# Depthwise convolution of a hybrid decoder block: 53 of 124 taps as products with diagonal matrices on TensorE, 71 on VectorE, none on GpSimd

## The chip, the cores and the metric

One core of a Trainium2 chip runs the whole kernel. The metric is the device time in microseconds; the kernel before took 1645.33 us in the median of three runs (1639.91 to 1645.91). Times of instructions come from one profiled execution, counted from the start of its span.

## The reference

One decoder layer over 512 tokens of width 1024. An input projection feeds two parallel halves: sparse attention (an indexer picks 128 keys per query; 8 heads of 64) and a Conformer convolution over 512 channels. Their outputs are joined, projected and added; then follow a mixture of 32 experts (top 4), a gated embedding and a last norm. What the change touches is the convolution:

```python
a, g = jnp.split(u + glu_b, 2, axis=-1)
h = a * jax.nn.sigmoid(g)
h = depthwise_conv(h, dw_w, kernel=31, causal) + dw_b
h = layer_norm(h, ln_g, ln_b)
return jax.nn.silu(h)
```

Each channel has 31 weights of its own; output token s sums weight k times the input of token s - 30 + k. With channels on partitions, 512 channels are four groups j of 128 and a tap is one operation over 128x512: 31 x 4 = 124 taps. All is float32; products of matrices are made from operands split into a rounded high part and a low remainder (fp32r), as high by high, high by low and low by high.

## The kernel before, in words

The work is written out by hand for each engine, with semaphores between them; there is no planner. In order of time: norm and transposes of x, the input projection, rotary embedding, indexer scores, selection of keys on VectorE, the projection of the convolution's inputs, then **the attention loop with the taps woven in**, the layer norm over channels, the output projection, routing, and a loop over 32 experts that takes most of the time.

The attention loop has 32 steps n, a head of a query tile t = n // 8 each; tile t sees t + 1 blocks of 128 keys. In a step:

- PE makes scores(n) (three fp32r products of 64 rows, L1400 to L1402), probs_transposed(n - 1) (L1459, one transpose for each block), values(n - 2) (L1468), and for some n attn_transposed (L1477). scores(n) waits for the logits of n - 2.
- VectorE adds the mask and takes the maximum (L1030, L1032), for n below 11 one round of selection for the last tile (L971, L972), for n = 8 the low part of a weight chunk (L885), then some taps, at some n a norm (L1010, L1013) and a split (L1020).
- ScalarE takes the exponential (L631), copies the transposed probabilities out of PSUM (L619), at n = 6 the high part of a chunk (hi1(10)), then makes products of taps (L608).
- GpSimd adds these products to the sums (L442).

Of the 124 taps, VectorE does groups j = 0 and 1 in one operation each (L999 for k = 0, L1002 for the others; two sums are taken in turn, each tap waits for the last one of its group). Groups 2 and 3 take two: ScalarE multiplies the padded input hpad by the weight into one of two buffers (L608; L604 for k = 0), GpSimd adds (L442). TAP_SHARES and PRODUCT_SHARES say how many a tile gets, and share() spreads them over its 8 heads. TAP_SHARES counts pairs of taps.

The loop is preceded by the GLU on VectorE (L990), and followed by the layer norm: PE sums over channels with a matrix of ones (L1513), VectorE subtracts the mean (L1049), ScalarE squares, PE sums again (L1520), while PE also runs the output projection (L1341 to L1345). b_up's addition and a memset on GpSimd wait for the last tap. SP's loads of expert weights wait for lo_done and, one of them, for the last score (s_done). TENSOR_SCALAR at L974 ends a selection.

Of the kernel before, what the change touches and what calls it, by code (L numbers as in the profile page):

```python
# [14 lines left out]
P = 128  # L15
# [30 lines left out]

DVE_J, POOL_J = (0, 1), (2, 3)
PRODUCT_SHARES = (10, 16, 18, 16)
TAP_SHARES = (0, 6, 12, 13)
PRODUCTS = [(k, j) for k in range(TAPS) for j in POOL_J]  # L50
ROPED = (4, 5, 6, 7, 0, 1, 2, 3)
# [8 lines left out]
def share(shares, n):  # L60

    t, hh = n // HEADS, n % HEADS
    return shares[t] * (hh + 1) // HEADS - shares[t] * hh // HEADS


def build(nc, x, p, w_in, w_out, g_mix, g_ffn, conv_glu_b, conv_dw_w, conv_dw_b, conv_ln_g, conv_ln_b,
# [3 lines left out]
    with ctx:  # L70
        def sb(name, shape, dt=F32, stack=ctx):
            return stack.enter_context(nc.sbuf_tensor(name, shape, dt))
# [26 lines left out]
        with ExitStack() as s1:  # L99

            tq = sb("tq", [P, 4, 4, SEQ], F32R, s1)
            reg_a = sb("reg_a", [P, 4224], F32, s1)
            r_hi = sb("r_hi", [P, NK, SEQ], F32R, s1)
            tmp = sb("tmp", [P, 2, 1024], F32, s1)
            rl = sb("rl", [P, 4, 512], F32, s1)
            lg = sb("lg", [P, 2, 512], F32, s1)
            uv = sb("uv", [P, NT, 68], F32, s1)
            work = sb("work", [P, 1152], F32, s1)
            mx = sb("mx", [P, 3, 32], F32, s1)
            m8 = sb("m8", [P, 8], F32, s1)  # L110
            attn = sb("attn", [P, 512], F32, s1)
            stage = sb("stage", [P, 128], F32, s1)
            stage2 = sb("stage2", [20, 128], F32, s1)
            wr = sb("wr", [P, NK, NE], F32, s1)
            prod1 = sb("prod1", [P, SEQ], F32, s1)
# [4 lines left out]
        prod = [pos[:, :, :].rearrange("p t n -> p (t n)"), prod1[:, :]]  # L120

# [9 lines left out]

        PADW = 30 + SEQ
        hpad = reg_a[:, 0:4 * PADW].rearrange("p (j n) -> p j n", j=NJ)
# [10 lines left out]
        xr_hi = r_hi[:, 0:4, :].rearrange("p a n -> p (a n)").rearrange("p (b k n) -> p b k n", b=2, k=NK)  # L144
        xr_lo = r_hi[:, 4:8, :].rearrange("p a n -> p (a n)").rearrange("p (b k n) -> p b k n", b=2, k=NK)

        with ExitStack() as s1b:
# [35 lines left out]
        with ExitStack() as s3:  # L183
# [30 lines left out]
        dve_seq = sem("dve_seq")  # L214
        ptap_done, prod_done, conv_done, rest_done, rlo_done, wr2_hi, wr2_lo, xr_done = (sem(n) for n in (
            "ptap_done", "prod_done", "conv_done", "rest_done", "rlo_done", "wr2_hi", "wr2_lo", "xr_done"))
        sq_done, ms_done, rs_done, xn_done = sem("sq_done"), sem("ms_done"), sem("rs_done"), sem("xn_done")
# [204 lines left out]
        def _(pool):  # L422
# [12 lines left out]

            for m in range(len(PRODUCTS)):
                k, j = PRODUCTS[m]
                if k > 0:
                    wait(prod_done, m + 1)
                    if m >= 2 * len(POOL_J):  # L440
                        wait(ptap_done, m - 2 * len(POOL_J) + 1)
                    nc.gpsimd.tensor_tensor(acc[:, j, :], acc[:, j, :], prod[m % 2], ALU.add).then_inc(ptap_done, 1)  # L442
            wait(ptap_done, (TAPS - 1) * len(POOL_J))
            wait(pv_done, 4 * HEADS)
            nc.gpsimd.memset(bup[64:P, :].bitcast(F32), 0.0).then_inc(bz_done, 1)


            wait(ptap_done, (TAPS - 1) * len(POOL_J))
            wait(s_bup, 32)
# [67 lines left out]
        def _(act):  # L517
# [73 lines left out]
            hi1(9)  # L591
            turn = iter(range(len(PRODUCTS)))

            def products(count):

                for _ in range(count):
                    m = next(turn, None)
                    if m is None:
                        return
                    k, j = PRODUCTS[m]  # L600
                    w = par[:, k * NJ + j:k * NJ + j + 1]
                    if k == 0:
                        act.wait_ge(glu_done, j + 1)
                        i = nc.scalar.activation(acc[:, j, :], hpad[:, j, 0:SEQ], ACT.Identity, bias=par[:, 132 + j:133 + j], scale=w)  # L604
                    else:
                        if m >= len(POOL_J) + 2:
                            act.wait_ge(ptap_done, m - len(POOL_J) - 1)
                        i = nc.scalar.activation(prod[m % 2], hpad[:, j, k:k + SEQ], ACT.Copy, scale=w)  # L608
                    i.then_inc(prod_done, 1)

            products(2)


# [12 lines left out]
            for n in range(32):  # L626
                kk = (n // HEADS + 1) * P
                act.wait_ge(lg_done, n + 1)
                if n >= 2:
                    act.wait_ge(pt_done, n - 1)  # L630
                nc.scalar.activation(probs[:, n % 2, 0:kk], lg[:, n % 2, 0:kk], ACT.Exp, bias=mx[:, 1, n:n + 1],  # L631
                                     scale=HD ** -0.5, accum_out=mx[:, 2, n:n + 1]).then_inc(exp_done, 1)
                if n >= 1:
                    pt_copy(n - 1)
                if n == 6:
                    hi1(10)
                products(share(PRODUCT_SHARES, n))
                if n % HEADS == 4 and n > HEADS:
                    attn_hi(n // HEADS - 1)
            pt_copy(31)  # L640
            products(len(PRODUCTS))
            attn_hi(NT - 1)

# [216 lines left out]
        def _(dve):  # L860
# [104 lines left out]
            dve.wait_ge(rtp_done, 8)  # L965
            V.memset(hpad[:, :, 0:30], 0.0)

# [16 lines left out]
            for j in range(NJ):  # L984
                if j < NJ - 1:
                    dve.wait_ge(conv_done, j + 1)
                else:
                    dve.wait_ge(used, 8)
                dve.wait_ge(glu_sig, j + 1)
                V.scalar_tensor_tensor(out=hpad[:, j, 30:30 + SEQ], in0=ps[:, 4 + j, :], scalar=par[:, 124 + j:125 + j],  # L990
                                       in1=sg[:, j, :], op0=ALU.add, op1=ALU.mult).then_inc(glu_done, 1)

            def tap(k):

                for j in DVE_J:
                    w = par[:, k * NJ + j:k * NJ + j + 1]
                    if k == 0:
                        dve.wait_ge(glu_done, j + 1)
                        i = V.tensor_scalar(acc[:, j, :], hpad[:, j, 0:SEQ], w, par[:, 132 + j:133 + j], ALU.mult, ALU.add)  # L999
                    else:  # L1000
                        dve.wait_ge(tap_done, (k - 1) * len(DVE_J) + j + 1)
                        i = V.scalar_tensor_tensor(out=acc[:, j, :], in0=hpad[:, j, k:k + SEQ], scalar=w, in1=acc[:, j, :],  # L1002
                                                   op0=ALU.mult, op1=ALU.add)
                    i.then_inc(tap_done, 1)

# [16 lines left out]

            taps = iter(range(TAPS))
            for n in range(32):
# [310 lines left out]
        def _(pe):  # L1335
# [136 lines left out]
            def attn_transposed(t):  # L1472
# [5 lines left out]
                i.then_inc(atp_done, 1)  # L1478

            pe.wait_ge(glu_sig, NJ)  # L1480
            for n in range(32):
# [27 lines left out]

            pe.wait_ge(tap_done, TAPS * len(DVE_J))  # L1510
            pe.wait_ge(ptap_done, (TAPS - 1) * len(POOL_J))
            for j in range(NJ):
# [265 lines left out]
```

## Time and profile before

| | |
|---|---|
| median of the runs | 1645.33 us |
| the profiled execution | 1645.1 us, span 1643.3 us |
| busy share of the span | PE 93%, DVE 85%, ACT 64%, POOL 24% |
| granted clock of TensorE, mean | 0.929 of full |
| VectorE taps (L1002) | 60 operations, 74.9 us, mean 1300 ns |

Engines: PE is TensorE, DVE VectorE, ACT ScalarE, POOL GpSimd, SP the queue of loads. L1002 is line 1002 of the kernel before. In a row of a group the number after the bar is its busy time in us and the mean of one in ns, after the second bar the idle time of the engine ahead of them. In a window the first number is its length. The granted clock is a share of 2.4 GHz; it has two levels, 1.00 and 0.50. Busy times of PE overlap, since products are pipelined; the distance between starts is the cost of one.

### The profile page before, as it was taken

Reading aid. Unit: us, or ns where it says so; the run is one execution under the profiler, and the core shown is the slowest. Engines: PE = TensorE matmul, PEld = TensorE weight load, DVE = VectorE, ACT = ScalarE, POOL = GpSimd, SP = SyncE. Lnnn points to the kernel's source line nnn. Section 1 sums busy time; section 2 is a strip of 40 time slices with the busy share of each in tenths; the row PEclk is TensorE's granted clock in tenths of the full one; section 3 lists DMA queues with packets and bytes.
Section 4 is the critical chain, followed back from the end, with each engine's and each line's share of the span. In section 5 each row is a group of like instructions: output and inputs, shape, how many; then the busy total and the mean of one; then the engine's idle time right before and its main releaser. Section 6 shows DMA issues by size and latency. Waiting matters only on the chain.

```text
span 1643.3 us, 20668 instructions
## 1 busy us (share of the span) xinstructions
PE 1531.0 (93%) x6832; PEld 1247.3 (76%) x6832; DVE 1392.7 (85%) x1321; ACT 1053.6 (64%) x902; POOL 397.9 (24%) x322
## 2 busy tenths in 40 slices
PE   6796779978999999999999999999999999999786
PEld 5675566767888888888888888888888888888575
DVE  4499995767999999899999998999999989999565
ACT  4234553435777777777777777777777777777444
POOL 0034874011222222222222222222222222220000
PEclk8987556959999999999999999999999999999788
DMA  6111000237999999999999999999999999999551
GB/s 241 52 60 54 16 0 20 106 142 272 353 362 357 359 344 356 355 362 358 367 354 355 353 366 352 363 364 360 360 357 350 361 366 360 366 367 361 204 200 52
DMA packets 93284, 456.38 MB, mean 278 GB/s; under 512 B 13224, under 2 KB 13880, under 8 KB 60408
## 3 DMA queue, kind: packets, MB, share of 16 engines
q1 hardware_dynamic: 83664, 438.19, 71.1%
q0 software_dynamic: 9216, 16.80, 2.7%
q10 hardware_dynamic: 360, 0.86, 0.2%
q8 instruction: 21, 0.34, 0.1%
q14 instruction: 23, 0.19, 0.0%
HBM read 451.60 MB, written 20.97 MB: 288 GB/s over the span
## 4 chain that ended last, share of the span: by engine, by line
PE 80%; DVE 14%; issue 2%; ACT 2%; DMA 1%; SPq 0%; ACTq 0%; DVEq 0%
PE ps L1341 24%; PE ps L1343 24%; PE ps L1345 24%; DVE reg_a L1002 3%; PE ps L1636 2%; DVE work L972 2%; PE ps L1591 2%; PE ps L1598 2%; DVE m L971 1%; DVE w_lo L885 1%; DVE h L1285 1%; PE ps L1584 1%; DVE lg L1030 1%; DMA h<-in_x_dram 0%; ACT sq L810 0%
## 5 line engine op out<-in xcount | busy, mean ns | idle before, releaser
L885 DVE TENSOR_TENSOR w_lo<-raw_a,w_hi 128x2048 fp32r<-128x2048 f32 (+1 forms) x268 | 613.2, 2305 | 102.2 <-ACT w_hi L538 99.9
L538 ACT ACTIVATE w_hi<-raw_a 128x2048 fp32r<-128x2048 f32 (+1 forms) x272 | 519.9, 1918 | 169.8 <-PE ps L1345 167.2
L885 DVE TENSOR_TENSOR w_lo<-raw_b,w_hi 128x2048 fp32r<-128x2048 f32 x128 | 292.9, 2289 | 46.2 <-ACT w_hi L538 46.1
L1341 PE MATMUL ps<-w_hi,x_hi 128*128 128x512 f32 x1024 | 288.9, 404 | 2.5 <-DVE w_lo L885 2.5
L538 ACT ACTIVATE w_hi<-raw_b 128x2048 fp32r<-128x2048 f32 x128 | 245.3, 1917 | 65.2 <-PE ps L1345 65.2
L1343 PE MATMUL ps<-w_lo,x_hi 128*128 128x512 f32 x1024 | 280.0, 395 | 0.0
L1345 PE MATMUL ps<-w_hi,x_lo 128*128 128x512 f32 x1024 | 279.6, 395 | 0.0
L1343 PEld LDWEIGHTS ps<-w_lo,x_hi 128*128 128x128 f32 x1024 | 193.3, 189 | 45.7
L1345 PEld LDWEIGHTS ps<-w_hi,x_lo 128*128 128x128 f32 x1024 | 192.9, 188 | 45.1
L1341 PEld LDWEIGHTS ps<-w_hi,x_hi 128*128 128x128 f32 x1024 | 186.5, 190 | 39.9 <-DVE w_lo L885 2.9
L481 POOL DMA_INDIRECT xg<-xn_rows,gidx x32 | 73.5, 2296 | 423.2 <-issue 385.3
L1341 PE MATMUL ps<-w_hi,a_hi 128*128 128x512 f32 x512 | 161.6, 397 | 3.1 <-DVE a_lo L1192 3.1
L1343 PE MATMUL ps<-w_lo,a_hi 128*128 128x512 f32 x512 | 161.0, 396 | 0.0
L1345 PE MATMUL ps<-w_hi,a_lo 128*128 128x512 f32 x512 | 160.9, 396 | 0.0
L489 POOL CAST sel<-cst 128x128 fp32r (+1 forms) x32 | 44.4, 1387 | 426.6 <-PE ps L1345 426.6
L1341 PEld LDWEIGHTS ps<-w_hi,a_hi 128*128 128x128 f32 x512 | 96.9, 189 | 26.1 <-DVE a_lo L1192 3.4
L1343 PEld LDWEIGHTS ps<-w_lo,a_hi 128*128 128x128 f32 x512 | 96.7, 189 | 23.2
L1345 PEld LDWEIGHTS ps<-w_hi,a_lo 128*128 128x128 f32 x512 | 96.7, 189 | 22.9
L494 POOL DMA_INDIRECT y_rows<-y_sb,dsti x32 | 86.1, 2689 | 70.3 <-ACT y_sb L740 61.4
L1002 DVE SCALAR_TENSOR_TENSOR reg_a<-reg_a,par 128x512 f32<-128x512 f32 x60 | 74.9, 1300 | 0.0
L471 POOL TENSOR_SCALAR onehot<-cst,pos_e 128x128 fp32r<-128x128 f32 x124 | 72.9, 598 | 6.5 <-POOL pos_e L468 6.5
L752 ACT ACTIVATE x_hi<-ps 128x512 fp32r<-128x512 f32 x64 | 34.9, 596 | 46.4 <-PE ps L1591 46.4
(227 smaller groups left out, 1867.7 us busy)
## 6 DMA issues: line engine op xcount, KB each, us to landing
raw_a<-in_w_up_dram SPq DMA_DIRECT2D x192, 1024.0 KB, 6.8
raw_b<-in_w_up_dram SPq DMA_DIRECT2D x64, 1024.0 KB, 6.9
raw_b<-in_w_down_dram SPq DMA_DIRECT2D x64, 1024.0 KB, 7.1
raw_a<-in_w_down_dram SPq DMA_DIRECT2D x64, 1024.0 KB, 8.8
raw_a<-in_w_in_dram SPq DMA_DIRECT2D x4, 1024.0 KB, 5.3
raw_a<-in_w_out_dram SPq DMA_DIRECT2D x4, 1024.0 KB, 4.9
y_in<-y_rows SPq DMA_DIRECT2D x4, 1024.0 KB, 4.9
raw_a<-y_rows SPq DMA_DIRECT2D x4, 1024.0 KB, 4.9
```

Of the source, the lines that this page charges most:

```text
L471: i = nc.gpsimd.tensor_scalar(onehot[:, t, :], cst[:, IOTA:IOTA + P], pos_e[:, t:t + 1], None, ALU.is_equal)
L481: pool.indirect_dma_start(xg[:, :], None, xn_rows, bass.IndirectOffsetOnAxis(ap=gidx[:, 0:1], axis=0), bounds_check=SEQ - 1, oob_is_err=Fa ...
L489: nc.gpsimd.tensor_copy(sel[:, :], cst[:, bass.ds(EYE + e, 1)].broadcast_to([P, P])).then_inc(sel_in, 1)
L494: pool.indirect_dma_start(y_rows, bass.IndirectOffsetOnAxis(ap=dsti[:, par, 0:1], axis=0), y_sb[:, :], None, bounds_check=TOP * SEQ - 1, o ...
L538: nc.scalar.activation(dst[:, 0:width], raw[:, 0:width], ACT.Copy).then_inc(hi_done, 1)
L752: nc.scalar.activation(x_hi[:, par, 4 * q:4 * q + 4, :], ps[:, 6 + q, :].rearrange("p (k c) -> p k c", k=4), ACT.Copy).then_inc(xhi_done, 1)
L885: V.tensor_tensor(dst[:, 0:width], raw[:, 0:width], high[:, 0:width].bitcast(F32), ALU.subtract).then_inc(lo_done, 1)
L972: link(V.match_replace(wk, m8[:, :], wk, TAKEN))
L1002: i = V.scalar_tensor_tensor(out=acc[:, j, :], in0=hpad[:, j, k:k + SEQ], scalar=w, in1=acc[:, j, :], op0=ALU.mult, op1=ALU.add)
L1341: mm(o, l_hi, r, start=start, stop=False)
L1343: mm(o, l_hi, r, start=False, stop=False)
L1345: i = mm(o, l_lo, r, start=False, stop=stop)
```

## The change

Groups 0 and 1 stay on VectorE, and so do the last 9 taps (k = 22 to 30) of group 2: 71 taps. The 31 of group 3 and the first 22 of group 2 become products of a diagonal matrix with the padded input, on PE. For each such tap ScalarE scales the identity by the weight's high part and by its low part (diagonals(), four buffers), and PE multiplies (pairs(), three products of 128x512 into PSUM bank 7). The padded input of groups 2 and 3 is split into h_hi (ScalarE) and h_lo (VectorE) ahead of the loop, the weights into par_round and par_lo at the start of the kernel. Bank 7 first sums group 3; ScalarE takes it out with the bias at n = END3 + 1 = 19, and PE waits for that before group 2. After the loop VectorE adds bank 7 to its own sum of group 2. GpSimd has no part in the taps. ScalarE makes the diagonals of head n + 1 in step n. PAIR_SHARES and TAP_SHARES now count single taps.

```diff
-DVE_J, POOL_J = (0, 1), (2, 3)
-PRODUCT_SHARES = (10, 16, 18, 16)
-TAP_SHARES = (0, 6, 12, 13)
-PRODUCTS = [(k, j) for k in range(TAPS) for j in POOL_J]
+DVE_TAP2 = 22
+PAIR_SHARES = (13, 14, 13, 13)
+TAP_SHARES = (1, 20, 25, 25)
+PAIRS = [(k, 3) for k in range(TAPS)] + [(k, 2) for k in range(DVE_TAP2)]
+DTAPS = [(k, j) for k in range(TAPS) for j in (0, 1, 2) if j < 2 or k >= DVE_TAP2]
+DIAGS = 4
...
+END3 = next(n for n in range(32) if sum(share(PAIR_SHARES, i) for i in range(n + 1)) >= TAPS)
...
+            diag = sb("diag", [P, DIAGS, P], F32R, s1)
...
-        PADW = 30 + SEQ
+        PAD = 32
+        PADW = PAD + SEQ
...
+            h_hi = sb("h_hi", [P, 2, PADW], F32R, s1d)
+            h_lo2 = sb("h_lo2", [P, PADW], F32R, s1d)
...
+            h_lo3 = sb("h_lo3", [P, PADW], F32R, s1e)
+        h_lo = {2: h_lo2, 3: h_lo3}
+        diag_lo = info[:, :, :, :].rearrange("p t e c -> p (t e c)").rearrange("p (s n) -> p s n", n=P)
+        par_round, par_lo = attn[:, 0:TAPS * NJ].bitcast(F32R), stage[:, 0:TAPS * NJ]
...
-            for m in range(len(PRODUCTS)):
-                k, j = PRODUCTS[m]
-                if k > 0:
-                    wait(prod_done, m + 1)
-                    if m >= 2 * len(POOL_J):
-                        wait(ptap_done, m - 2 * len(POOL_J) + 1)
-                    nc.gpsimd.tensor_tensor(acc[:, j, :], acc[:, j, :], prod[m % 2], ALU.add).then_inc(ptap_done, 1)
-            wait(ptap_done, (TAPS - 1) * len(POOL_J))
+            wait(lo_done, POOL_LO[-1] + 1)
...
-            wait(ptap_done, (TAPS - 1) * len(POOL_J))
...
+            act.wait_ge(par_in, 2)
+            nc.scalar.activation(par_round, par[:, 0:TAPS * NJ], ACT.Copy).then_inc(parr_done, 1)
...
+            for jj in (1, 0):
+                act.wait_ge(glu_done, NJ)
+                nc.scalar.activation(h_hi[:, jj, :], hpad[:, 2 + jj, :], ACT.Copy).then_inc(hhi_done, 1)
+            act.wait_ge(parlo_done, 1)
+            turn = iter(range(len(PAIRS)))
+
+            def diagonals(count):
 
                 for _ in range(count):
                     m = next(turn, None)
                     if m is None:
                         return
-                    k, j = PRODUCTS[m]
-                    w = par[:, k * NJ + j:k * NJ + j + 1]
-                    if k == 0:
-                        act.wait_ge(glu_done, j + 1)
-                        i = nc.scalar.activation(acc[:, j, :], hpad[:, j, 0:SEQ], ACT.Identity, bias=par[:, 132 + j:133 + j], scale=w)
-                    else:
-                        if m >= len(POOL_J) + 2:
-                            act.wait_ge(ptap_done, m - len(POOL_J) - 1)
-                        i = nc.scalar.activation(prod[m % 2], hpad[:, j, k:k + SEQ], ACT.Copy, scale=w)
-                    i.then_inc(prod_done, 1)
-
-            products(2)
-
+                    k, j = PAIRS[m]
+                    c = k * NJ + j
+                    if m >= DIAGS:
+                        act.wait_ge(pair_done, m - DIAGS + 1)
+                    nc.scalar.activation(diag[:, m % DIAGS, :], ident, ACT.Copy, scale=par[:, c:c + 1])
+                    nc.scalar.activation(diag_lo[:, m % DIAGS, :], ident, ACT.Copy, scale=par_lo[:, c:c + 1]).then_inc(diag_done, 1)
+
+            diagonals(share(PAIR_SHARES, 0))
...
-                products(share(PRODUCT_SHARES, n))
+                if n < 31:
+                    diagonals(share(PAIR_SHARES, n + 1))
+                if n == END3 + 1:
+                    act.wait_ge(pair_done, TAPS)
+                    nc.scalar.activation(acc[:, 3, :], ps[:, 7, :], ACT.Identity, bias=par[:, 135:136]).then_inc(acc3_done, 1)
...
-            products(len(PRODUCTS))
...
+            dve.wait_ge(parr_done, 1)
+            V.tensor_tensor(par_lo, par[:, 0:TAPS * NJ], par_round.bitcast(F32), ALU.subtract).then_inc(parlo_done, 1)
...
+                V.scalar_tensor_tensor(out=hpad[:, j, PAD:PAD + SEQ], in0=ps[:, 4 + j, :], scalar=par[:, 124 + j:125 + j],
...
+            for jj in (1, 0):
+                dve.wait_ge(hhi_done, 2 - jj)
+                V.tensor_tensor(h_lo[2 + jj][:, :], hpad[:, 2 + jj, :], h_hi[:, jj, :].bitcast(F32), ALU.subtract).then_inc(hlo_done, 1)
+
+            def tap(m):
+
+                k, j = DTAPS[m]
+                w = par[:, k * NJ + j:k * NJ + j + 1]
+                o = PAD - TAPS + 1 + k
+                first = (k - 1, j) not in DTAPS
+                if first:
+                    dve.wait_ge(glu_done, j + 1)
+                    i = V.tensor_scalar(acc[:, j, :], hpad[:, j, o:o + SEQ], w, par[:, 132 + j:133 + j], ALU.mult, ALU.add)
+                else:
+                    dve.wait_ge(tap_done, DTAPS.index((k - 1, j)) + 1)
+                    i = V.scalar_tensor_tensor(out=acc[:, j, :], in0=hpad[:, j, o:o + SEQ], scalar=w, in1=acc[:, j, :],
+                                               op0=ALU.mult, op1=ALU.add)
+                i.then_inc(tap_done, 1)
...
+            taps = iter(range(len(DTAPS)))
...
+            dve.wait_ge(pair_done, len(PAIRS))
+            dve.wait_ge(tap_done, len(DTAPS))
+            V.tensor_tensor(acc[:, 2, :], acc[:, 2, :], ps[:, 7, :], ALU.add).then_inc(acc2_done, 1)
...
+            pair_turn = iter(range(len(PAIRS)))
+
+            def pairs(count):
+                for _ in range(count):
+                    m = next(pair_turn, None)
+                    if m is None:
+                        return
+                    k, j = PAIRS[m]
+                    o = PAD - TAPS + 1 + k
+                    if k == 0:
+                        pe.wait_ge(hlo_done, 4 - j)
+                        if m:
+                            pe.wait_ge(acc3_done, 1)
+                    pe.wait_ge(diag_done, m + 1)
+                    d_hi, d_lo, last = diag[:, m % DIAGS, :], diag_lo[:, m % DIAGS, :], m + 1 in (TAPS, len(PAIRS))
+                    mm(ps[:, 7, :], d_hi, h_hi[:, j - 2, o:o + SEQ], start=(k == 0), stop=False)
+                    mm(ps[:, 7, :], d_hi, h_lo[j][:, o:o + SEQ], start=False, stop=False)
+                    mm(ps[:, 7, :], d_lo, h_hi[:, j - 2, o:o + SEQ], start=False, stop=last).then_inc(pair_done, 1)
...
+                pairs(share(PAIR_SHARES, n))
...
-            pe.wait_ge(tap_done, TAPS * len(DVE_J))
-            pe.wait_ge(ptap_done, (TAPS - 1) * len(POOL_J))
+            pe.wait_ge(tap_done, len(DTAPS))
+            pe.wait_ge(acc3_done, 1)
+            pe.wait_ge(acc2_done, 1)
```

## Rows read from the trace of the kernel before

**Rows 1.** Timeline of PE behind the attention loop: start us, us, engine, line, idle before

```profile
268.16 1.11 PE L1477 MATMUL ps<-cst,attn 128*128 128x128 f32 x4 [1.02 <-DVE attn L1013]
269.07 4.76 PE L1513 MATMUL ps<-reg_a,cst 128*128 128x512 f32 x8
...
282.06 3.60 PE L1520 MATMUL ps<-tmp,cst 128*128 128x512 f32 x8
```

**Rows 2.** The chain that ended last, by line, 142.3 to 268.2 us

```profile
by line: DVE reg_a L1002 42.8%; issue 13.5%; DVE lg L1030 9.2%; DVE work L972 5.1%; PE ps L1468 4.2%; DVE m L971 3.9%; PE ps L1459 2.4%; DVE w_lo L885 2.3%; PE ps L1400 2.2%; DVE mx L1032 2.2%; PE ps L1477 2.1%; DVE attn L1013 1.7%; DVE tq 
```

**Rows 3.** Busy time by window: us, PE, PEld, DVE, ACT, POOL, PE clock, DMA

```profile
142.37:158.18 15.81, 11.21 (x40) 9.04 (x40) 14.45 (x49) 13.62 (x34) 8.77 (x7) 0.50 0.00 0
158.18:189.21 31.03, 20.84 (x78) 16.96 (x79) 28.85 (x51) 18.92 (x46) 26.75 (x18) 0.50 0.10 35
189.21:227.51 38.30, 28.82 (x101) 22.57 (x101) 37.99 (x52) 21.04 (x44) 30.72 (x20) 0.50 0.00 0
227.51:264.46 36.95, 30.55 (x113) 24.69 (x113) 36.44 (x54) 20.88 (x42) 24.10 (x16) 0.50 0.00 1
```

**Rows 4.** Groups by line and shape, VectorE, 142.3 to 268.2 us

```profile
L1002 DVE SCALAR_TENSOR_TENSOR reg_a<-reg_a,par 128x512 f32<-128x512 f32 x60 | 74.9, 1300 | 0.0
...
L999 DVE TENSOR_SCALAR reg_a<-reg_a,par 128x512 f32<-128x512 f32 x2 | 3.0, 1558 | 0.0
...
L974 DVE TENSOR_SCALAR work<-work 128x512 f32<-128x512 f32 x1 | 0.4, 427 | 0.0
```

**Rows 5.** Timeline of VectorE and GpSimd: start us, us, engine, line

```profile
193.22 6.13 DVE L1002 SCALAR_TENSOR_TENSOR reg_a<-reg_a,par 128x512 f32<-128x512 f32 x4
...
199.94 1.40 DVE L1002 SCALAR_TENSOR_TENSOR reg_a<-reg_a,par 128x512 f32<-128x512 f32 x2
...
261.73 2.73 DVE L1002 SCALAR_TENSOR_TENSOR reg_a<-reg_a,par 128x512 f32<-128x512 f32 x4
...
197.09 1.72 POOL L442 TENSOR_TENSOR reg_a<-reg_a,prod 128x512 f32<-128x512 f32 x1
202.02 1.77 POOL L442 TENSOR_TENSOR reg_a<-reg_a,pos 128x512 f32<-128x512 f32 x1 [3.21 <-ACT pos L608]
```

**Rows 6.** Groups, ScalarE, 142.3 to 268.2 us

```profile
L608 ACT ACTIVATE prod<-reg_a,par 128x512 f32<-128x512 f32 x30 | 21.5, 716 | 8.2 <-POOL reg_a L442 7.9
...
L631 ACT ACTIVATE rl<-lg,mx 128x128 f32<-128x128 f32 x8 | 3.2, 398 | 1.9 <-DVE mx L1032 1.8
```

**Rows 7.** Timeline of PE in the projection of the convolution

```profile
91.78 0.39 PE L1345 MATMUL ps<-tq,w_lo 128*128 128x512 f32 x1
...
92.48 0.40 PE L1345 MATMUL ps<-tq,w_lo 128*128 128x512 f32 x1
```

**Rows 8.** Timeline of PE: heads of query tiles 2 and 3

```profile
210.88 0.90 PE L1459 MATMUL ps<-cst,rl 128*128 128x128 f32 x3
...
214.14 0.90 PE L1459 MATMUL ps<-cst,rl 128*128 128x128 f32 x3
...
231.51 0.79 PE L1400 MATMUL ps<-r_hi 64*128 64x512 f32 x1
232.10 0.62 PE L1401 MATMUL ps<-r_lo,r_hi 64*128 64x512 f32 x1
232.53 0.62 PE L1402 MATMUL ps<-r_hi,r_lo 64*128 64x512 f32 x1
...
235.73 0.79 PE L1400 MATMUL ps<-r_hi 64*128 64x512 f32 x1
```

**Rows 9.** Windows, PE alone: busy time, granted clock, DMA

```profile
70.00:75.00 5.00, 2.36 (x22) 1.00 0.00 0
141.00:142.00 1.00, 0.00 (x0) 0.85 0.00 0
240.00:245.00 5.00, 5.00 (x21) 0.50 0.00 0
271.00:272.00 1.00, 1.00 (x3) 0.80 0.94 205
```

More of the change, by code:

```diff
@@ L114, in build @@
             wr = sb("wr", [P, NK, NE], F32, s1)
-            prod1 = sb("prod1", [P, SEQ], F32, s1)
+            diag = sb("diag", [P, DIAGS, P], F32R, s1)
             tri_r = sb("tri_r", [P, 2 * P], F32R, s1)
@@ L119, in build @@
         roped = xn
-        prod = [pos[:, :, :].rearrange("p t n -> p (t n)"), prod1[:, :]]
         def t_hi(k, cols):
@@ L145, in build @@
         xr_lo = r_hi[:, 4:8, :].rearrange("p a n -> p (a n)").rearrange("p (b k n) -> p b k n", b=2, k=NK)
+        with ExitStack() as s1d:
+            sb("under_tmp2", [P, 4 * 4096 + 128], F32, s1d)
+            h_hi = sb("h_hi", [P, 2, PADW], F32R, s1d)
+            h_lo2 = sb("h_lo2", [P, PADW], F32R, s1d)
+        with ExitStack() as s1e:
+            sb("under_hpad3", [P, 8192 + 3 * PADW], F32, s1e)
+            h_lo3 = sb("h_lo3", [P, PADW], F32R, s1e)
+        h_lo = {2: h_lo2, 3: h_lo3}
+        diag_lo = info[:, :, :, :].rearrange("p t e c -> p (t e c)").rearrange("p (s n) -> p s n", n=P)
+        par_round, par_lo = attn[:, 0:TAPS * NJ].bitcast(F32R), stage[:, 0:TAPS * NJ]
         with ExitStack() as s1b:
@@ L214, in build @@
         dve_seq = sem("dve_seq")
-        ptap_done, prod_done, conv_done, rest_done, rlo_done, wr2_hi, wr2_lo, xr_done = (sem(n) for n in (
-            "ptap_done", "prod_done", "conv_done", "rest_done", "rlo_done", "wr2_hi", "wr2_lo", "xr_done"))
+        conv_done, rest_done, rlo_done, wr2_hi, wr2_lo, xr_done = (sem(n) for n in (
+            "conv_done", "rest_done", "rlo_done", "wr2_hi", "wr2_lo", "xr_done"))
+        parr_done, parlo_done, diag_done, pair_done, hhi_done, hlo_done, acc3_done, acc2_done = (sem(n) for n in (
+            "parr_done", "parlo_done", "diag_done", "pair_done", "hhi_done", "hlo_done", "acc3_done", "acc2_done"))
         sq_done, ms_done, rs_done, xn_done = sem("sq_done"), sem("ms_done"), sem("rs_done"), sem("xn_done")
@@ L591, in _ @@
             hi1(9)
-            turn = iter(range(len(PRODUCTS)))
-            def products(count):
+            for jj in (1, 0):
[4 more added lines that the diff above has]
+            def diagonals(count):
                 for _ in range(count):
@@ L965, in _ @@
             dve.wait_ge(rtp_done, 8)
-            V.memset(hpad[:, :, 0:30], 0.0)
+            V.memset(hpad[:, :, 0:PAD], 0.0)
             def select(t, r):
@@ L989, in _ @@
                 dve.wait_ge(glu_sig, j + 1)
-                V.scalar_tensor_tensor(out=hpad[:, j, 30:30 + SEQ], in0=ps[:, 4 + j, :], scalar=par[:, 124 + j:125 + j],
+                V.scalar_tensor_tensor(out=hpad[:, j, PAD:PAD + SEQ], in0=ps[:, 4 + j, :], scalar=par[:, 124 + j:125 + j],
                                        in1=sg[:, j, :], op0=ALU.add, op1=ALU.mult).then_inc(glu_done, 1)
[L993 to L1004, printed above, removed]
+            for jj in (1, 0):
[14 more added lines that the diff above has]
+                i.then_inc(tap_done, 1)
             def attn_norm(t):
@@ L1021, in attn_lo @@
                                 t_four(0, 0, t).bitcast(F32), ALU.subtract).then_inc(alo_done, 1)
-            taps = iter(range(TAPS))
+            taps = iter(range(len(DTAPS)))
             for n in range(32):
```

## The prediction

> **What bounds the kernel now.** The change touches only the attention stretch before the expert loop, so I read that stretch, not the whole page. It runs from the first logits operation of VectorE at 142.37 us to the transposes of the last query tile at 268.16 us [rows 1]. First the chain of waits of the stretch: VectorE's taps (L1002) hold 42.8% of it, and another 13.5% is "issue", an engine that waits for nothing that the profile shows [rows 2]. Then the windows by query tile: VectorE is busy 14.45, 28.85, 37.99 and 36.44 us of 15.81, 31.03, 38.30 and 36.95, while PE, at a granted clock of 0.50, is busy 11 to 31 us of each [rows 3]. VectorE is the bound. Third the groups: 60 taps take 74.9 us, mean 1.30 us, and the two that start a sum 3.0 us [rows 4]. Last the timeline, for why a tap has that mean: the four that begin at 193.22 take 6.13 us while GpSimd adds back to back, up to its operation of 197.09; the next one begins at 202.02, and the two taps of 199.94, in this pause, take 1.40 us; the four at 261.73, when GpSimd is running out of work, take 2.73 [rows 5]. So a tap costs 0.70 us alone and about 1.53 beside GpSimd. The reader is to see that GpSimd, the idlest engine, sets VectorE's pace.
>
> **VectorE, the sum.** The stretch of VectorE lasts 264.46 - 142.37 = 122.1 us [rows 5]. Of it 74.9 + 3.0 = 77.9 are taps [rows 4]; 44.2 are logits, selection, splits, norms and gaps, and stay. After the change there are 71 taps: 68 accumulating ones at 0.70 = 47.6, and three first ones. Those are tensor_scalar, 1.56 us beside GpSimd, and 0.43 for the nearest such operation [rows 4]; I take 0.46, so 1.4. New on VectorE: two splits of the padded halves (544 columns, at the tap's rate 0.75 each, 1.5), about 0.8 of waiting for ScalarE's first copy of 544 columns (0.72 for 512 [rows 6]), and one addition of PSUM into the sum, 0.7. Total 44.2 + 47.6 + 1.4 + 1.5 + 0.8 + 0.7 = 96.2 us.
>
> **PE, the sum.** 53 taps go to PE with three products each (high by high, high by low, low by high), 159 products of 128x512. At the higher level of the clock one takes 0.235 us: two L1345 starts with two others between them are 0.70 apart [rows 7]. At the lower level, 1.2 GHz, it takes 0.43 (232.10 to 232.53 [rows 8]). So a tap costs PE 0.70 or 1.29 us, all of them 37 or 68. A head of the last tile takes 4.22 us of PE when it runs without waiting (231.51 to 235.73), one of the third tile 3.26 (210.88 to 214.14) [rows 8]; by the same step the second has 2.30 and the first 1.34. Eight of each are 89 us. **At the lower level PE would need 89 + 68 = 157 us, at the higher about 45 + 37 = 82**, against 96.2 of VectorE. In the last tile it is 2.1 + 1.63 x 0.70 = 3.25 per head against 0.8 + 3.1 x 0.70 + 0.2 = 3.2 on VectorE: level. So the clock decides.
>
> **The clock.** At 240 to 245 us PE was busy 5.00 of 5.00 and had 0.50; at 70 to 75 it was busy 2.36 and had 1.00; at 141 to 142, after idleness, it fell; at 271 to 272, under the 128x512 products that began at 269.07, it rose [rows 9, 1]. So busy time alone does not raise it: transposes, 64-column products and half-height products did not, full-size products did, and once high it outlived a half-busy stretch. The new products are of the kind that raised it, and in the first tile PE at the lower level would need 1.34 + 2.1 us a head against VectorE's 1.9: it would be dense, 60% of it with full-size products. I take it to rise within some 6 us and stay. The Trainium skill speaks against leaning on PE's busy share here: TensorE: Matmul & The Clock Gate, Part 4: PE-mode transpose, says that transposes don't count as PE activity in the way matmuls do. The row of 240 to 245 us agrees. By it alone the stretch would stay low and the sum be that of the first rival; by the row at 271 it rises.
>
> **ScalarE and GpSimd.** ScalarE loses 60 products of 0.72 us (43 us) and gains 106 scalings of the identity, 128x128. No row has one; an exponential of 128x128 takes 0.40 [rows 6], of which about 0.3 is spacing. Bounds 0.15 and 0.4 each, 16 to 42 us; I take 0.3, 32 us. In the first tile, 13 taps, that is 1.0 us a head beside an exponential and a copy, 1.6 of VectorE's 1.9, so the diagonals arrive just in time, and hi1(10) at head 6, a copy of four times the columns of an L608, makes them late once: I take 1.3 us lost. GpSimd loses all its additions; its memset and b_up addition come earlier and nobody waits. SP's queue is not touched: its loads that wait for s_done or lo_done move with the stretch. The rounding of the weights at the start puts an operation on ScalarE and one on VectorE ahead of the splits; at most 0.6 us, I take 0.3.
>
> **Where stalls go.** (1) The start: PE is at the lower level and behind by about 3.4 - 1.9 us a head for two heads, 2.7 us lost. (2) Bank 7 serves j=3 and then j=2. At head 19 PE waits until ScalarE has done the exponential, a copy, four diagonals and the evacuation: 0.8 + 1.5 + 1.5 after the logits, then two taps, a value product and the scores, so VectorE gets its scores 3.5 us late. Bounds 0 (hidden by lead) and 7 (the clock falls in the pause). (3) The end: VectorE waits for all pairs before its last norm; PE issued them long before, no cost. Losses 2.7 + 1.3 + 3.5 = 7.5.
>
> **Sum.** 96.2 + 7.5 = 103.7, so VectorE ends at 246.1; the norm brings the transposes to 247.1 instead of 268.16: 21.1 us gained. At the higher clock the four transposes save 0.5 and the first column sum 4.76 - 3.60 = 1.2 [rows 1]. Behind it PE streams to the expert loop as before and all moves with it. 21.1 + 1.6 - 0.3 = 22.4. The profiled execution took 1645.1 (span 1643.3), 0.2 below the median of 1645.33; 1645.1 - 22.4 gives 1623.
>
> **Rivals.** First, the clock stays low through the stretch. PE becomes the bound: from 144.6 (after the GLU splits) 157 us plus some 5 of waits, transposes at 307 instead of 268, 39 later: 1684. For it: all four windows stand at 0.50 with a busy PE [rows 3]. Against: the rise at 271 to 272 [rows 9]. It decides wherever a head's PE time exceeds VectorE's 3 us, 0.13. Second, the clock rises late or falls again: each head at the lower level costs 157/32 - 3 = 1.9 us more, so 5 to 12 of them take back 10 to 23 us: 1633 to 1646, 0.17. Third, taps don't get faster, because the second price is not GpSimd's but comes from ScalarE or PE traffic: 71 taps at 1.3 are 92 instead of 78, with 3.0 of new work and 0.3 at the start against a shorter tail: 1661. Against it, the two at 199.94 with PE and ScalarE at work: 0.03.
>
> **How the numbers follow.** Forecast 0.67, its own range 1613 (no stalls, cheaper diagonals) to 1631. The range 1613 to 1646 takes in the second rival; outside are the first, the third and some 0.04 of ends. A measurement here tells about 0.5% (8.2 us) from no change: faster (below 1637.1) is the forecast and half of the second rival, 0.76; within, 0.08; slower 0.16.
>
> **What would show it.** Taps with a mean near 0.72 us and no "issue" between them; the clock at 1.00 from about 150 us on; VectorE still above 90% busy in the stretch; a gap on PE of 3 us at head 19; s_done and the expert loop 21 to 24 us earlier. A clock of 0.50 after 160 us, or waits of VectorE for PE L1402 in every head, would make it wrong, as would taps above 1 us.

## The result and the profile after

The changed kernel takes 1636.36 us in the median of five runs (1629.1 to 1637.42), against 1645.33 before (1639.91 to 1646.64 over five): 0.9937 of it, 95% interval 0.9911 to 0.9963. It is faster by 9 us where 22 were forecast. The profiled execution took 1636.4, span 1634.5.

First VectorE and ScalarE of the stretch, in groups by line and shape (answers to [rows 4, 6]):

```profile
L1025 DVE SCALAR_TENSOR_TENSOR reg_a<-reg_a,par 128x512 f32<-128x512 f32 x68 | 47.0, 745 | 0.1
...
L1022 DVE TENSOR_SCALAR reg_a<-reg_a,par 128x512 f32<-128x512 f32 x3 | 1.6, 544 | 0.1
L1012 DVE TENSOR_TENSOR h_lo<-reg_a,h_hi 128x544 fp32r<-128x544 f32 x2 | 1.4, 722 | 0.7 <-ACT h_hi L607 0.7
...
L1069 DVE TENSOR_TENSOR reg_a<-reg_a,ps 128x512 f32<-128x512 f32 x1 | 0.7, 689 | 0.1
```

```profile
L622 ACT ACTIVATE info<-cst,stage 128x128 fp32r<-128x128 f32 x53 | 20.6, 389 | 0.0
L621 ACT ACTIVATE diag<-cst,par 128x128 fp32r<-128x128 f32 x53 | 20.6, 389 | 0.0
```

The 68 accumulating taps take 745 ns where the 60 took 1300, and what is new on VectorE is short: 1.4 us of splits and 0.7 of the last addition. Next the windows by query tile, columns as in [rows 3]; the shorter ones behind them follow the clock from the first tile to the pause at head 19:

```profile
143.95:172.11 28.16, 28.16 (x84) 21.82 (x84) 15.01 (x51) 15.60 (x51) 0.00 (x0) 0.51 0.00 0
172.11:199.73 27.62, 25.17 (x114) 19.97 (x115) 25.83 (x59) 15.45 (x53) 0.00 (x0) 0.81 0.11 39
199.73:230.85 31.12, 27.61 (x136) 22.12 (x137) 23.17 (x52) 17.33 (x52) 0.00 (x0) 0.84 0.00 1
230.85:258.02 27.17, 27.17 (x164) 22.02 (x163) 24.48 (x53) 18.18 (x50) 0.00 (x0) 1.00 0.01 2
144.00:170.00 26.00, 26.00 (x75) 20.18 (x76) 14.23 (x49) 15.48 (x51) 0.00 (x0) 0.50 0.00 0
172.00:174.00 2.00, 2.00 (x12) 1.55 (x11) 1.86 (x4) 1.24 (x5) 0.00 (x0) 1.00 0.00 0
178.00:180.00 2.00, 1.04 (x3) 0.64 (x4) 1.93 (x5) 1.85 (x7) 0.00 (x0) 0.60 0.55 229
208.00:210.00 2.00, 0.00 (x0) 0.00 (x0) 1.97 (x6) 1.60 (x6) 0.00 (x0) 0.78 0.00 0
210.00:218.00 8.00, 6.61 (x20) 5.41 (x21) 2.43 (x7) 1.75 (x5) 0.00 (x0) 0.50 0.01 2
```

The tiles took 15.8, 31.0, 38.3 and 37.0 us; now 28.2, 27.6, 31.1 and 27.2. The last three gain 20.4 together, the first loses 12.4 and begins 1.6 later, after the two new splits. **In the first tile PE is busy 28.16 of 28.16 us at 0.50, and VectorE 15.01**: PE has become its bound, at a granted clock of 0.50; the experiments below tell the clock's part from the products' own. The clock reaches 1.00 at 172 us, after 28 us of PE without a gap, and does not stay: it falls in 178 to 180, late in a pause of PE of 2.24 us, and again in 208 to 210, in a pause of 3.51 us. The waits of the same stretch (who waited <- for whom: total us, times, longest):

```profile
DVE lg L1053 <- PE ps L1428: 12.9, 11, 5.5
DVE lg L1053 <- issue: 8.6, 4, 2.2
```

The longest is behind the hand-over of PSUM bank 7 at head 19. The timelines of ScalarE, PE and VectorE there (start, us, engine, line; in brackets the idle time before):

```profile
209.08 0.47 ACT L631 ACTIVATE rl<-ps 128x384 f32<-128x384 f32 x1
209.45 0.39 ACT L621 ACTIVATE diag<-cst,par 128x128 fp32r<-128x128 f32 x1
...
210.33 0.39 ACT L622 ACTIVATE info<-cst,stage 128x128 fp32r<-128x128 f32 x1
210.62 0.67 ACT L653 ACTIVATE reg_a<-ps,par 128x512 f32<-128x512 f32 x1
```

```profile
207.33 0.55 PE L1485 MATMUL ps<-cst,rl 128*128 128x128 f32 x3
211.39 0.76 PE L1521 MATMUL ps<-h_hi,diag 128*128 128x512 f32 x1 [3.51 <-issue]
```

```profile
216.75 0.56 DVE L1053 CUSTOM_DVE_ANT_0 lg<-ps,work 128x384 f32<-128x384 f32 x1 [5.50 <-PE ps L1428]
...
221.64 0.56 DVE L1053 CUSTOM_DVE_ANT_0 lg<-ps,work 128x384 f32<-128x384 f32 x1 [2.14 <-PE ps L1428]
```

PE transposes until 207.9, then can only wait: ScalarE first copies, makes four diagonals and only then, at 210.62, empties the bank. The scores stand behind the pairs on PE, so VectorE gets two sets late, by 5.50 and 2.14 us. Last the tail, the answer to [rows 1], from PE's timeline:

```profile
260.51 0.66 PE L1503 MATMUL ps<-cst,attn 128*128 128x128 f32 x4 [1.02 <-DVE attn L1036]
261.00 3.60 PE L1560 MATMUL ps<-reg_a,cst 128*128 128x512 f32 x8
```

The transposes begin at 260.51 instead of 268.16, 7.7 earlier; they and the column sum then save 0.45 and 1.16 us at the higher clock. That makes 9.3; the two profiled executions are 8.7 apart, and 0.6 us stay open.

### The profile page after: what moved, and what is told of

Read it like the earlier page. It is cut to its first block, busy times and chain, and to the rows that moved or that the text cites. A ratio compares the mean times of both kernels' runs of the same rounds, so it can differ in the third digit from the quotient of the medians.

```text
span 1634.5 us, 20873 instructions
## 1 busy us (share of the span) xinstructions
PE 1546.1 (95%) x6991; PEld 1259.5 (77%) x6991; DVE 1365.9 (84%) x1334; ACT 1047.7 (64%) x950; POOL 304.9 (19%) x262
## 4 chain that ended last, share of the span: by engine, by line
PE 86%; DVE 10%; ACT 2%; issue 1%; DMA 1%; SPq 0%; ACTq 0%; DVEq 0%
PE ps L1367 24%; PE ps L1369 24%; PE ps L1371 24%; PE ps L1683 2%; PE ps L1638 2%; PE ps L1645 2%; DVE w_lo L900 1%; DVE work L989 1%; DVE m L988 1%; DVE h L1311 1%; PE ps L1494 1%; PE ps L1521 1%; PE ps L1522 1%; PE ps L1523 1%; PE ps L1485 1%
## 5 line engine op out<-in xcount | busy, mean ns | idle before, releaser
L755 ACT ACTIVATE y_sb<-ps,gate_y 128x1024 f32<-128x1024 f32 x32 | 35.8, 1118 | 43.3 <-PE ps L1371 43.3
```

The source lines that it names most:

```text
L755: nc.scalar.activation(y_sb[:, :], ps[:, 4:6, :].rearrange("p a n -> p (a n)"), ACT.Copy, scale=gate_y[:, par, :]).then_inc(y_done, 1)
```

## The experiments

Each kernel is the changed one with one edit, unless it says otherwise, and is compared with the kernel before on the same chip (median there 1644.95, 1644.92 or 1644.39 us). "Below the changed kernel" goes by that kernel's median of 1636.36 us. Its own executions spread over 8 us, so a difference of a few us from it is not clear.

**The hand-over alone.** ScalarE empties bank 7 at the start of step 19, ahead of the exponential:

```diff
+                if n == END3 + 1:
+                    act.wait_ge(pair_done, TAPS)
+                    nc.scalar.activation(acc[:, 3, :], ps[:, 7, :], ACT.Identity, bias=par[:, 135:136]).then_inc(acc3_done, 1)
                 kk = (n // HEADS + 1) * P
                 act.wait_ge(lg_done, n + 1)
...
-                if n == END3 + 1:
-                    act.wait_ge(pair_done, TAPS)
-                    nc.scalar.activation(acc[:, 3, :], ps[:, 7, :], ACT.Identity, bias=par[:, 135:136]).then_inc(acc3_done, 1)
```

> Bank 7 is taken out by ScalarE at the start of step 19, ahead of its exponential, instead of at the end of that step. Theory (a late hand-over stops PE, PE's clock falls in the pause, and both together cost 7.6 us at heads 20 and 21): PE's gap of 3.5 us before the first product of group 2 goes below 1 us, the clock stays at 1.00 there, VectorE's waits for scores at heads 20 and 21 (5.5 and 2.1 us in the changed kernel) fall under 1 us in sum, and the time is 5 to 7 us below the changed kernel's. Rival (the pause is slack that later heads would have spent waiting on PE anyway): the gap goes, but waits turn up in the last two tiles and the time falls by under 2 us.

Measured: 1628.03 us (1623.58 to 1630.9), ratio 0.9909 (0.9875 to 0.9944), 8 us below the changed kernel. PE's timeline at head 19:

```profile
201.72 0.55 PE L1485 MATMUL ps<-cst,rl 128*128 128x128 f32 x3
202.02 0.48 PE L1521 MATMUL ps<-h_hi,diag 128*128 128x512 f32 x1
```

The pair follows the transposes without a gap, VectorE's two waits shrink to 0.48 and 0.92 us, and the third tile takes 24.9 us instead of 31.1. One thing besides is in these runs: in this profile the first tile took 26.3 us instead of 28.2, so some 2 of the 8 us are the clock's, which it owes to the execution and not to the edit. The hand-over was worth about 6, an estimate from the 6.2 us of the third tile. Between the two kernels with a filled pause that follow, the medians give it 4.3 (1622.39 and 1618.07).

**The clock alone, by keeping PE from idling.** Between its first scores and the first pair, PE had nothing to do for 7.67 us. Here it multiplies 34 times into banks 2 and 3, which the next steps overwrite; nobody reads these products:

```diff
                 scores(n)
+                for q in range(34 if n == 0 else 0):
+                    mm(ps[:, 2 + q % 2, :], t_hi(4 + q % 4, slice(0, P)), t_hi(4 + q % 4, slice(0, SEQ)), start=True, stop=True)
```

> PE fills its idle 7.5 us between the first scores and the first diagonal product with 34 products of 128x512 whose result nobody reads (banks 2 and 3). Theory (the first tile takes 28 us instead of some 17 because PE enters it at the lower clock and stays there): the clock stays at 1.00 through the first tile, its heads are 1.9 to 2.4 us apart, the first tile takes 16 to 19 us and the time falls by 8 to 12 us. Rival 1 (the waits of the first tile are the diagonals' on ScalarE): the clock is high but the heads stay over 3 us apart, no gain. Rival 2 (the mix of the loop can't hold the clock): it falls within a few us of the start, gain under 4 us.

Measured: 1622.39 us (1621.68 to 1626.86), ratio 0.9871 (0.9845 to 0.9897): 14 us below the changed kernel, above what was expected. Its windows by query tile:

```profile
144.33:163.38 19.05, 17.20 (x85) 13.04 (x84) 14.99 (x50) 15.40 (x51) 0.00 (x0) 1.00 0.00 1
163.38:190.36 26.98, 24.27 (x114) 19.06 (x115) 25.64 (x58) 15.42 (x53) 0.00 (x0) 0.87 0.11 40
190.36:220.95 30.59, 27.08 (x136) 21.70 (x137) 23.17 (x53) 17.33 (x52) 0.00 (x0) 0.89 0.00 1
```

The same work that held PE for 28.16 us now fills 17.20 of 19.05, at 1.00. The hand-over is as it was (waits of 4.86 and 2.25 us), and so is the third tile. The profiled execution is the slowest of the four, 1626.86 us: it lies 9.5 below that of the changed kernel, and 9.1 of these are the first tile's. Where the rest of the median's 14 came from, no trace shows.

**Both edits.**

> Both edits of the two kernels before. If the two losses are separate, the gains add: 13 to 18 us below the changed kernel, near 1620, which is the time that was predicted (1623). If one only moves the other's wait, the sum is near the larger of the two gains alone.

Measured: 1618.07 us (1617.74 to 1619.74), ratio 0.9849 (0.9823 to 0.9876).

```profile
144.49:164.49 20.00, 18.11 (x84) 13.74 (x84) 15.01 (x51) 15.40 (x51) 0.00 (x0) 0.94 0.00 1
164.49:191.46 26.97, 26.15 (x114) 20.67 (x115) 25.64 (x58) 15.41 (x53) 0.00 (x0) 0.79 0.11 40
191.46:216.32 24.86, 24.01 (x136) 19.29 (x137) 23.16 (x52) 17.23 (x52) 0.00 (x0) 1.00 0.00 1
216.32:239.96 23.64, 23.64 (x138) 18.74 (x137) 20.96 (x46) 16.59 (x46) 0.00 (x0) 1.00 0.01 1
```

```profile
DVE lg L1053 <- PE ps L1428: 6.5, 9, 2.2
```

What was expected came: 18 us less than the changed kernel and 27 less than before, waits of VectorE for scores 6.5 us instead of 12.9. The gains of 8 and 14 do not add up to 22, as some 2 of the 8 were the clock's. The clock fell at 162 us (0.52 in 162 to 166, 0.50 in 166 to 172, PE busy throughout), right behind a short pause of PE:

```profile
161.09 0.50 PE L1521 MATMUL ps<-h_hi,diag 128*128 128x512 f32 x1 [1.16 <-ACT info L622]
```

In the kernel with the filler alone a pause of 1.15 us at the same head left it at 1.00, so not every fall can be told from the pause ahead of it. And yet the second tile took its 27 us: at heads 9 to 12 VectorE, with a chunk's split and selections of its own, never waits for scores, so a low clock is paid for in some heads only.

**Fewer pairs early, so that the low clock costs nothing.**

```diff
-PAIR_SHARES = (13, 14, 13, 13)
+PAIR_SHARES = (3, 16, 16, 18)
```

> PAIR_SHARES (3, 16, 16, 18) instead of (13, 14, 13, 13): ten pairs leave the first tile. Theory (at the lower clock the first tile is bound by PE): with 0.4 pairs a head PE needs 1.34 + 0.5 us, VectorE's 1.9 bounds it again and the first tile takes 16 to 18 us. Whether that is kept depends on the clock in the second tile, where 2 pairs a head need 2.3 + 2.6 us at the lower level against some 3.2 of VectorE: if the clock rises there within 6 us, the time falls by 5 to 9 us; if it stays low for all of the tile, the 11 us come back (8 x 1.7 us) and the time is the same within 3 us.

Measured: 1633.02 us (1628.9 to 1634.24), ratio 0.993 (0.9907 to 0.9953): 3 us less, which is not clear of the changed kernel's spread (its ratio was 0.9937, 0.9911 to 0.9963). Windows of the first three tiles:

```profile
144.10:164.18 20.08, 15.54 (x50) 12.15 (x51) 15.00 (x50) 11.10 (x35) 0.00 (x0) 0.50 0.00 0
164.18:191.15 26.97, 25.93 (x120) 20.46 (x121) 25.70 (x59) 16.59 (x57) 0.00 (x0) 0.86 0.11 40
191.15:224.48 33.33, 30.06 (x144) 24.07 (x145) 23.61 (x52) 18.97 (x58) 0.00 (x0) 0.85 0.00 0
```

The first tile falls to 20.1 us at a clock of 0.50: with three pairs in it PE is busy 15.5 us and no bound. But the third grows to 33.3, and the last, from its first logits to its last, from 23.6 to 26.5. The hand-over is now in step 22, VectorE waits 5.7 us at head 23 for it and then in nearly every head. Of the 8 us won in the first tile at most 3 are left; the gain of 5 to 9 that was expected did not come.

**The price of a tap, on the kernel before.** GpSimd counts but doesn't add; the sums of groups 2 and 3 are left out:

```diff
-                    nc.gpsimd.tensor_tensor(acc[:, j, :], acc[:, j, :], prod[m % 2], ALU.add).then_inc(ptap_done, 1)
+                    pool.sem_inc(ptap_done)
```

> The kernel before without the 60 additions on GpSimd (the sums of groups 2 and 3 lack all taps but the first); all other instructions stay. Theory (a tap costs 0.70 us alone and 1.5 beside a GpSimd addition): L1002 falls from a mean of 1300 ns to about 745, VectorE has some 34 us less to do in the stretch, PE at the lower clock (3.3 and 4.2 us a head) becomes the bound in the last two tiles, and the time falls by 20 to 28 us. Rival (the second price comes from ScalarE or PE): the taps keep 1.3 us and the time stays within 3 us.

Measured: 1619.75 us (1616.13 to 1622.26), ratio 0.9843 (0.9821 to 0.9865). The group of the taps and the windows by tile:

```profile
L1002 DVE SCALAR_TENSOR_TENSOR reg_a<-reg_a,par 128x512 f32<-128x512 f32 x60 | 41.4, 744 | 0.0
...
L999 DVE TENSOR_SCALAR reg_a<-reg_a,par 128x512 f32<-128x512 f32 x2 | 1.0, 544 | 0.0
```

```profile
140.56:156.38 15.82, 11.21 (x40) 9.04 (x40) 14.46 (x50) 13.51 (x34) 0.00 (x0) 0.50 0.00 0
156.38:179.59 23.21, 19.22 (x72) 15.60 (x73) 20.15 (x51) 18.15 (x46) 0.00 (x0) 0.50 0.13 47
179.59:205.77 26.18, 26.18 (x96) 21.23 (x97) 22.75 (x51) 20.20 (x44) 0.00 (x0) 0.50 0.00 0
205.77:238.00 32.23, 32.23 (x119) 25.95 (x120) 24.71 (x53) 20.23 (x42) 0.00 (x0) 0.50 0.00 1
```

The same 60 operations take 744 ns instead of 1300: 33 us of VectorE were GpSimd's doing. The two first taps, which start a sum and read none, go from 1558 ns to 544. The whole gained 25, for in the last two tiles PE, busy without a gap at 0.50, is the next bound. The Trainium skill, SBUF — State Buffer, "SBUF: two separate sides", has VectorE and GpSimd share one port pair under an exclusive lock, taken for a whole instruction. 744 against 1300 ns agrees that they hinder each other; the means don't tell a lock from a shared port.

**One product of three.** High by high alone; the two low products are left out. It tells PE from the diagonals as the bound of the first tile:

```diff
-                    mm(ps[:, 7, :], d_hi, h_hi[:, j - 2, o:o + SEQ], start=(k == 0), stop=False)
-                    mm(ps[:, 7, :], d_hi, h_lo[j][:, o:o + SEQ], start=False, stop=False)
-                    mm(ps[:, 7, :], d_lo, h_hi[:, j - 2, o:o + SEQ], start=False, stop=last).then_inc(pair_done, 1)
+                    mm(ps[:, 7, :], d_hi, h_hi[:, j - 2, o:o + SEQ], start=(k == 0), stop=last).then_inc(pair_done, 1)
```

> The changed kernel with one of the three products of a pair (high by high; the two low products are left out). Theory (PE at the lower clock bounds the first tile): a head of it needs 1.3 to 1.5 + 0.7 us of PE instead of 3.5, the first tile takes 17 to 20 us instead of 28, though the clock stays at 0.50 and probably for longer, since fewer full-size products run; the later tiles then need 3.0, 4.0 and 4.9 us a head of PE at the lower clock, so they may turn slower than in the changed kernel. Rival (diagonals bound the first tile): it stays at 28 us, as the diagonals are all still made.

Measured, in one execution: 1646.68 us. Its windows:

```profile
144.03:163.81 19.78, 18.68 (x57) 13.74 (x58) 15.00 (x50) 15.38 (x51) 0.00 (x0) 0.50 0.00 0
163.81:192.43 28.62, 26.11 (x86) 20.00 (x87) 25.75 (x58) 15.39 (x53) 0.00 (x0) 0.50 0.10 38
192.43:227.42 34.99, 32.07 (x109) 25.49 (x110) 23.70 (x52) 17.32 (x52) 0.00 (x0) 0.50 0.00 0
227.42:261.44 34.02, 34.02 (x116) 26.68 (x117) 21.07 (x45) 16.57 (x46) 0.00 (x0) 0.50 0.00 1
```

The first tile takes 19.8 us with all its diagonals, at the lower clock: they are no bound. What followed had been named as possible, not how far it would go: with two thirds of the new products gone the clock stayed at 0.50 in all four tiles, the last took 34.0 us up to its last logits where the changed kernel took 23.6, and in this one execution the kernel was no faster than the one before. Less work for PE gave a longer stretch.

**The late diagonals.** Both edits, and chunk 10's two halves moved from steps 6 and 8 to 12 and 14:

```diff
-                if n == 6:
+                if n == 12:
                     hi1(10)
...
-                if n == 8:
+                if n == 14:
                     dve.wait_ge(lo_done, 10)
                     lo1(10)
```

> The filler and the early hand-over, and the split of weight chunk 10 moved from steps 6 and 8 to steps 12 and 14. Theory (ScalarE's copy of 1.9 us makes the diagonals of head 7 late, which shows as VectorE's wait of 2.2 us at head 8): the wait at head 8 falls below 0.5 us, the time by 1 to 3 us against the kernel with both edits (1618). Rival: the copy costs the same wherever it stands, no gain.

Measured: 1618.72 us (1616.96 to 1621.72), ratio 0.985 (0.9832 to 0.9868), no change. The first tile drops from 20.0 to 17.7 us, the second rises from 27.0 to 28.1, and a wait of 2.13 us appears at head 14 for the 2.22 that went at head 8. The 1.2 us that the two tiles keep don't show in the medians (1618.72 and 1618.07).

**Is it the kind of work, or the idleness?** The pause is filled with 66 transposes of 128x128 instead of 34 products:

```diff
+                for q in range(66 if n == 0 else 0):
+                    nc.tensor.transpose(ps[:, 2 + q % 2, 0:P], h[:, q % 4, 0:P], ident)
```

> The changed kernel with the same idle time of PE filled, but with 66 transposes of 128x128 instead of 34 products of 128x512. Theory (what keeps the clock is the kind of work, not that PE is busy): PE is busy without a gap from 136 to 144 us, yet the clock is at 0.50 in the first tile, which takes 25 to 29 us, and the time is that of the changed kernel within 4 us. Rival (any work keeps it): the clock stays at 1.00, the first tile takes 19 to 20 us, 8 to 12 us gained as with the products.

Measured: 1624.23 us (1619.78 to 1627.6), ratio 0.9884 (0.9864 to 0.9904). PE's timeline, then windows of PE alone (busy time, granted clock, DMA):

```profile
135.56 7.43 PE L1529 MATMUL ps<-cst,h 128*128 128x128 f32 x66
```

```profile
137.00:143.00 6.00, 5.98 (x55) 1.00 0.00 0
150.00:160.00 10.00, 8.77 (x46) 1.00 0.01 2
```

In the changed kernel the same stretch reads:

```profile
137.00:143.00 6.00, 0.00 (x0) 0.82 0.00 0
```

The theory that transposes count for nothing fell. PE that transposed kept 1.00 and carried it through the first tile, which took 19.1 us; with an idle PE the clock fell. The Trainium skill, TensorE: Matmul & The Clock Gate, Part 4: PE-mode transpose, says that the higher clock doesn't engage for transposes; the 1.00 of 137 to 143 us goes against that for keeping a clock. Whether transposes could raise one from 0.50 was not tried.

**Eight more taps to PE**, on top of both edits:

```diff
-DVE_TAP2 = 22
-PAIR_SHARES = (13, 14, 13, 13)
-TAP_SHARES = (1, 20, 25, 25)
+DVE_TAP2 = 30
+PAIR_SHARES = (13, 21, 14, 13)
+TAP_SHARES = (1, 14, 24, 24)
```

> Filler and early hand-over, and eight more taps of group 2 go to PE, all in the second tile: PAIR_SHARES (13, 21, 14, 13), TAP_SHARES (1, 14, 24, 24). Theory (with the clock high VectorE bounds the loop and PE has about 1 us a head to spare in the second tile): VectorE has 8 taps of 0.70 us less, 5.6 us, the second tile falls from 27.0 to about 22 us, the time to 1612 to 1615. Rival (PE or ScalarE's diagonals bind there, since 2.6 pairs a head need 1.8 us of PE and 1.5 of ScalarE beside the rest): VectorE waits for scores in the second tile and the time stays at 1617 to 1620.

Measured: 1618.15 us (1615.73 to 1620.04), ratio 0.9845 (0.9832 to 0.9859), no change. The second tile:

```profile
162.31:190.30 27.99, 26.29 (x135) 20.70 (x136) 21.77 (x52) 19.71 (x66) 0.00 (x0) 1.00 0.11 39
```

It takes 28.0 us instead of some 22, though the clock is at 1.00 in all of it. VectorE has 5.6 us less to do and waits for PE's scores instead: 1.98 and 2.08 us at heads 13 and 16, 10.4 us over the loop against 6.5. The rival holds. The edit also moves the hand-over of bank 7 from step 19 to step 15, and no run tells its part from that of the eight taps. Eight taps more on PE gain nothing, so the split of 53 to 71 is about level.

**The changed kernel again**, unedited, beside the last.

> The changed kernel itself once more, on the chip of this call, to see how its time goes with the clock from run to run. Theory (its time hangs on when the clock rises in the first tile): its runs spread over some 8 us and order by the mean granted clock, the slowest at 0.952 and the fastest at 0.960, while the kernel with filler and early hand-over spreads over 2 us. Rival: the spread has another source and does not order by the clock.

Measured: 1637.39 us (1636.89 to 1638.09), ratio 0.996 (0.9944 to 0.9975), with clocks of 0.951 to 0.953 over the whole kernel, and waits at the hand-over of 5.50 and 2.18 us. Of the first five runs those of 1629.1 and 1630.0 us had 0.959 and 0.960, those of 1636.36 to 1637.42 had 0.952 and 0.953: the 8 us of spread go with the clock. The spread itself did not come again: it is 1.2 us here, all at the lower clock, and the two later kernels with filler and early hand-over spread over 4.8 and 4.3 us, not 2. That the filler steadies the time is not shown. The gain over the kernel before is 7 us here and 9 there.

## Why the prediction was wrong

The direction was right; the size was wrong, 9 us instead of 22. The range of 1613 to 1646 held the result, the forecast's own of 1613 to 1631 did not. Point by point:

- **What bounds it, and the taps.** Right: 744 ns without GpSimd, measured alone, and 745 after, against 0.70 taken. Taps, first taps, splits and the last addition took 47.0 + 1.6 + 1.4 + 0.7 = 50.7 us, against 51.2 in the sum. Only the first taps were undersized, 0.54 us each against 0.46. The third rival is out. (The 264.46 us that the sum starts from stand in [rows 3], not in [rows 5].)
- **Diagonals.** Right: 106 of 0.39 us at 0.29 from start to start, 0.3 taken. hi1(10) makes them late once: VectorE waits 2.2 us at head 8 in the kernel with both edits, where 1.3 had been taken. In the changed kernel itself PE is the bound there.
- **PE's sum by level.** Right: 0.43 us a product at the lower level (158.59 to 159.02 in the trace, at 0.50), and 28.16 / 8 = 3.52 us a head in the first tile for the 3.44 worked out.
- **The clock, the step that failed: "I take it to rise within some 6 us and stay."** It rose after 28 us and fell twice. The first tile took 28.2 us where 15.8 + 0.5 for its tap + 2.7 + 1.3 = 20.3 had been summed: 7.9 lost. (The 2.7 is itself a slip: two heads at 3.44 - 1.9 are 3.1.) With PE kept from idling before it, it took 19.05. The evidence had been a rise at 271 us [rows 9]; but the fall at 141 to 142, two rows above, was the one that decided: the clock was high until PE went idle for 7.67 us just ahead of the stretch. I asked which work raises it, when the question was what lets it fall. That transposes don't count in the way matmuls do (the Trainium skill, TensorE: Matmul & The Clock Gate, Part 4: PE-mode transpose), which stood beside the row of 240 to 245 us, did not hold either for a clock that is already high. A clock of 0.50 after 160 us had been named as a sign that the forecast is wrong, and it came. So did the second rival, at 0.17, with its time of 1633 to 1646. In part that is luck: its 1.9 us a head was too dear, as the first tile's eight heads lost 9.1 us by the clock (28.16 against 19.05), 1.1 each, and the hand-over made up part of the difference.
- **Stall (2), the hand-over.** Foreseen with its place and its cause, mis-sized: 5.50 + 2.14 = 7.6 us instead of 3.5. The upper bound of 7 was given for a clock that falls in the pause, and that is what 0.50 in 210 to 218 shows; the measured wait lies even above it. 4.1 lost.
- **The last norm.** It was put down without a wait; VectorE waited 0.71 us there for PE's last values (L1494). The pairs themselves were long done, as stall (3) has it. 0.7 lost.
- **The tail.** Right: 0.45 + 1.16 against 0.5 + 1.2.

7.9 + 4.1 + 0.7 = 12.7 of the 13.4 us by which the transposes were late (260.51 for 247.1); the rest of 0.7 no run took apart; small waits of VectorE for scores, of 0.2 to 1.3 us each, may stand behind it. With both losses treated the kernel takes 1618 us, 5 below the forecast. The forecast had itself counted 2.7 and 3.5 us for these two stalls, and the filler and the early hand-over take them away as well; without them it would have been 1617.

That the clock falls because PE idles ahead of the loop is shown by two kinds of filling, after which it stayed at 1.00. The later falls stand behind pauses as well (2.24, 3.51 and 1.16 us), but a pause of 1.15 us had no fall behind it. Why it came back at 172 us in one execution and earlier in another, and not at all in the one with one product of three, stays open.

## What to carry to other kernels

Before work is moved to TensorE, price it at both levels of its clock, and look in the windows at what TensorE does just before: a pause of 7.67 us ahead of the moved work let the clock fall here, and products that nobody reads, put into the pause, gave 14 us back. Where one PSUM bank serves two sums in turn, put its evacuation at the head of the other engine's step, not behind that step's own work: what is queued behind the waiting products is late too, here two sets of scores. A GpSimd that adds on the side can nearly double the price of VectorE's operations (1300 against 744 ns for a tap here); test it by taking the additions away.

## What was not expected of the hardware

- The granted clock stayed at 0.50 under 26 us of PE busy without a gap (144 to 170), and, without a gap too, through the last tile of the kernel before without its additions (32.23 busy of 32.23) and of the one with one product of three (34.02 of 34.02).
- Transposes kept it at 1.00 (5.98 us busy of 6.00).
- A pause of PE of 1.16 us stood right ahead of one fall; one of 1.15 us at the same head of another kernel had none behind it.
- Fewer products on PE made the stretch slower than in the changed kernel: with one of three the clock stayed at 0.50 in all four tiles, and the last took 34.0 us up to its last logits against 23.6. This is one execution.
